# Streaming encoder: fp16 halves of the input rows made in row order and transposed by DMA

### What does this kernel compute?

```python
def _layer(x, ...):                      # x_prompt: 4096 tokens, x_sample: 64; D_MODEL = 1024
    h = _rmsnorm(x, norm_g)              # the rows that this change moves
    u = jnp.einsum('btd,de->bte', h, w_in)              # 1024 -> 11 splits of 256
    a_b, a_c, a_x, a_g, b_v, b_a, b_g, c_u, c_g, x_q, x_g = jnp.split(u, 11, axis=-1)
    y_a = a_b * conv3(a_c * a_x) * silu(a_g)
    z = conv31(b_v * sigmoid(b_a)) + bias               # depthwise, 31 taps
    y_b = silu(layernorm(z)) * silu(b_g)
    y_c = (group_linear(trailing_means(c_u) - c_u) + bias) * scale * silu(c_g)
    y_x = cross_attention(x_q, 256 memory tokens) * silu(x_g)
    return x + concat(y_a, y_b, y_c, y_x) @ w_out       # then a final RMSNorm
```

### What was edited?

From the second chunk on, the row tiles no longer pass through PSUM. ScalarE and VectorE make both fp16 halves in row order, in `row16` and, for the second tile, in the memory that `gm` had; four DMA transposes (two tiles, two halves) then write them into `h_hi` and `h_lo`. The transposes go out on SyncE's queue behind the tenth w_out piece, and the next chunk's first projection waits for them. `xb` is loaded earlier, and the second tile's normalisation moves from the out projection to the last taps. The first chunk's own rows still go through PSUM. `SCRATCH`, an allocation size, goes from 1024 to 512.

```diff
 SLOTS = [... "x_g",
-         "zb", "t0", "t1", "t2", "t3"]
+         "zb"]
+        row16 = sb("row16", [P, 2, D], F16)
+        row16s = [row16, gm[:, :].bitcast(F16).rearrange("p (s d) -> p s d", s=2)]
...
+            def rows_across(rows):                                   # SyncE
+                for t, m in enumerate(rows):
+                    for half, dst in enumerate((h_hi, h_lo)):
+                        sp.dma_start(dst[:, :, t * P:t * P + m], row16s[t][0:m, half, :],
+                                     transpose=True).then_inc(rows_in[t].sem, 16)
...
+                    if q == 4 and x_next is not None and not (type(i) is int and i == 0):
+                        sp.wait_ge(row_lo_ok.sem, row_lo_ok.at(i, 1))
+                        sp.dma_start(xb[:, :], x_next).then_inc(x_in.sem, 16)
...
-                    if q == 8 and x_next is not None:
-                        v = NFIRST - 2 if type(i) is int and i == 0 else i * len(SLOTS) + NFIRST - 2
-                        sp.wait_ge(u_ready.sem, v)
-                        sp.dma_start(xb[:, :], x_next).then_inc(x_in.sem, 16)
-                if x_after is not None:
-                    sp.wait_ge(u_ready.sem, i * len(SLOTS) + NFIRST)
-                    sp.dma_start(xb[0:x_after.shape[0], :], x_after).then_inc(x_in.sem, 16)
+                    if q == 9 and rows:
+                        sp.wait_ge(row_lo_ok.sem, row_lo_ok.at(i, len(rows)))
+                        if x_after is not None:
+                            sp.dma_start(xb[0:x_after.shape[0], :], x_after).then_inc(x_in.sem, 16)
+                        rows_across(rows)
...
                 if name == ORDER[0]:                                 # TensorE, project
-                    pe.wait_ge(h_lo_ok.sem, h_lo_ok.at(i, 4 if n == N else 2))
+                    if type(i) is int and i == 0:
+                        pe.wait_ge(h_lo_ok.sem, 4)
+                    else:
+                        for t, _, _ in tiles(n):
+                            pe.wait_ge(rows_in[t].sem, rows_in[t].at(i, 0))
...
                 z_back(i, n)
-                if nxt:
-                    transposes(i, *nxt[0])
                 out_half(i, n, 0)
-                out_half(i, n, 1, nxt[1] if len(nxt) > 1 else None)
+                out_half(i, n, 1)
...
+            def row_hi(i, j, t, m):                                  # ScalarE
+                act.wait_ge(x_scaled.sem, j + 1)
+                if needed(rows_in[t].at(i, 0)):
+                    act.wait_ge(rows_in[t].sem, rows_in[t].at(i, 0))
+                nc.scalar.activation(row16s[t][0:m, 0, :], xb[0:m, :], ACT.Copy).then_inc(row_hi_ok.sem, 1)
...
                 probs_hi(i, n, 0)
+                if row0:
+                    row_hi(i, *row0)
                 exps(i, n, 1)
...
+                if row1:
+                    squares(row1[0], row1[2], i)
                 probs_hi(i, n, 1)
...
                 scaled_out(i, n, "b_g", gate[:, 0, :, 0:n], ACT.Silu, bg_ok)
+                if row1:
+                    row_hi(i, *row1)
...
+            def row_lo(i, j, t, m):                                  # VectorE
+                dve.wait_ge(row_hi_ok.sem, row_hi_ok.at(i, t + 1))
+                nc.vector.tensor_tensor(row16s[t][0:m, 1, :], xb[0:m, :], row16s[t][0:m, 0, :],
+                                        ALU.subtract).then_inc(row_lo_ok.sem, 1)
...
                 softmax_max(i, n, 1)
+                if row0:
+                    row_lo(i, *row0)
                 taps(i, n, 18, 20)
...
                 probs_lo(i, n, 1)
-                taps(i, n, 23, TB)
+                if row1:
+                    rows_rms(row1[0], row1[2])
+                taps(i, n, 23, 26)
+                if row1:
+                    rows_scale(row1[0], row1[2])
+                taps(i, n, 26, TB)
                 prepare(7)
                 prepare(8)
+                if row1:
+                    row_lo(i, *row1)
...
-                if nxt:
-                    rows_lo(i, nxt[0][4], nxt[0][1], 0, nxt[0][2])
                 for q in range(WST, PIECES):
                     piece_lo(i, q)
-                    if q == KT + 2 and len(nxt) > 1:
-                        rows_rms(nxt[1][0], nxt[1][2])
-                    if q == KT + 5 and len(nxt) > 1:
-                        rows_scale(nxt[1][0], nxt[1][2])
...
-                    if q == KT + 7 and len(nxt) > 1:
-                        rows_lo(i, nxt[1][4], nxt[1][1], 1, nxt[1][2])
```

More of the change, by code:

```diff
@@ L62 @@
     FIRST += [f"w{_n + AHEAD}"] if _n + AHEAD < NG else []
-FIRST += ["zb", "n0", "n1", "n2", "n3"]
+FIRST += ["zb"]
 NFIRST = len(FIRST)
@@ L82 @@
 TINY = 2.0 ** -86
-SCRATCH = 1024
+SCRATCH = 512
 def encoder_program(nc, x_prompt, x_sample, mem_prompt, state_conv_a, state_conv_b, state_pool,
@@ L205, in encoder_program @@
         h_hi_ok, h_lo_ok = signal("h_hi_ok", 4), signal("h_lo_ok", 4)
+        row_hi_ok, row_lo_ok = signal("row_hi_ok", 2), signal("row_lo_ok", 2)
+        rows_in = [signal(f"rows_in{t}", 32) for t in range(2)]
         u_ready = signal("u_ready", len(SLOTS))
@@ L236, in slot @@
             k = SLOTS.index(name)
-            if type(i) is int and i == CHUNKS:
-                return NFIRST + len(SLOTS) * (CHUNKS - 1) - 2 + k + 1, U[(NFIRST - 2 + k) % 3]
-            return (i - 1) * len(SLOTS) + NFIRST + k + 1, U[(NFIRST + k) % 3]
+            return (i - 1) * len(SLOTS) + NFIRST + k + 1, U[(NFIRST + 1 + k) % 3]
         EMPTIED = {"b_a": (sig_ok, 1), "b_v": (glu_ok, 1), "x_q": (q_lo, 1), "c_u": (cu_ok, 1),
@@ L254, in emptied @@
                 name, j = FIRST[n], 0
-                if name[0] == "n":
-                    name, j = "t" + name[1], 1
             else:
                 k = SLOTS.index(name)
[L259 to L264, removed]
+                name, j = (SLOTS[k - 3], i) if k >= 3 else (("x_g", "zb", "c_g")[k], i - 1)
             if name[0] == "t" and name[1:].isdigit():
-                return h_lo_ok.sem, h_lo_ok.at(j, int(name[1]) + 1)
+                return h_lo_ok.sem, int(name[1]) + 1
             s, c = EMPTIED[name]
@@ L349, in store_states, with sync_chunk @@
                 sp.dma_start(a[0, 0], yc[0:HA, 0, :]).then_inc(stored_st.sem, 16)
-            def sync_chunk(i, n, x_here, y_here, x_next, x_after):
+            def rows_across(rows):
[3 more added lines that the diff above has]
+                                     transpose=True).then_inc(rows_in[t].sem, 16)
+            def sync_chunk(i, n, x_here, y_here, x_next, x_after, rows):
                 if type(i) is int and i == 0:
+                    sp.wait_ge(row_lo_ok.sem, 1)
+                    sp.dma_start(xb[:, :], x_next).then_inc(x_in.sem, 16)
                     sp.wait_ge(wlo_ok.sem, FT)
@@ L397, in prompt_chunk @@
                            x_prompt[0, bass.ds(nxt, P), :] if nxt is not None else None,
-                           x_prompt[0, bass.ds(after, P), :] if after is not None else x_sample[0] if nxt is not None else None)
+                           x_prompt[0, bass.ds(after, P), :] if after is not None else x_sample[0] if nxt is not None else None,
+                           [P, P] if nxt is not None else [SAMPLE])
             prompt_chunk(0, [0, P], N + P, 2 * N)
@@ L405, in _ @@
             prompt_chunk(LAST, [LAST * N, LAST * N + P], None, None)
-            sync_chunk(CHUNKS, SAMPLE, [x_sample[0, :, :]], [y_sample[0, :, :]], None, None)
+            sync_chunk(CHUNKS, SAMPLE, [x_sample[0, :, :]], [y_sample[0, :, :]], None, None, [])
             sp.wait_ge(stored_st.sem, 96)
@@ L420, in three, with transposes @@
                 return nc.tensor.matmul(out, a_lo, b_hi, start=False, stop=last)
-            def transposes(i, names, j, rows=xb):
-                m = j[1]
-                pe.wait_ge(x_scaled.sem, j[0] + 1)
+            def transposes(names, j, rows):
+                i, m = 0, P
+                pe.wait_ge(x_scaled.sem, j + 1)
                 for h, name in enumerate(names):
@@ L545, in z_back, with out_half @@
                 ins.then_inc(u_ready.sem, 1)
-            def out_half(i, n, half, nxt=None):
+            def out_half(i, n, half):
                 banks = sps if half == 0 else qps
@@ L564, in out_half @@
                         keys_t(1)
-                    if nxt and a == 5:
-                        transposes(i, *nxt)
             def keys_t(k):
@@ L597, in memory_products, with chunk @@
                     ins.then_inc(kvp.sem, 1)
-            def chunk(i, n, nxt):
+            def chunk(i, n):
                 first = type(i) is int and i == 0
@@ L654, in _ @@
             pe.wait_ge(ident_ok.sem, 2)
-            transposes(0, ("t0", "t1"), (0, P), ob[:, 0])
-            transposes(0, ("t2", "t3"), (1, P), ob[:, 1])
+            transposes(("t0", "t1"), 0, ob[:, 0])
+            transposes(("t2", "t3"), 1, ob[:, 1])
             pe.wait_ge(tiny_ok.sem, 1)
@@ L663, in _ @@
             ins.then_inc(ctr.sem, 1)
```

(75 more changed lines are left out.)

### What did one profiled run look like?

The page is one execution under the profiler, slowest core; times in us unless marked ns, Lnnn a source line. Parts: engine busy times, 40 slices in busy tenths (PEclk is TensorE's granted clock), DMA queues, the critical chain, the costliest instruction groups (busy, mean ns, idle before and its releaser), DMA issues.

```text
span 1625.2 us, 34067 instructions
## 1 busy us (share of the span) xinstructions
PE 1525.6 (94%) x12262; PEld 1322.4 (81%) x12262; DVE 1296.9 (80%) x3323; ACT 682.9 (42%) x1378; POOL 194.9 (12%) x164
## 2 busy tenths in 40 slices
PE   5678999999999999999999999999999999999986
PEld 4567888888888888888888888888888888888875
DVE  6578786968788796978778797978879697878867
ACT  7465434343433335343433435343433534343344
POOL 0011000111111011111110011111101111111100
PEclk9889999999999999999999999999999999999988
DMA  9504303122221402222220412222130322222124
GB/s 284 172 1 131 104 21 117 64 84 77 90 90 40 141 19 89 91 74 87 90 91 19 145 35 84 90 78 90 61 120 19 108 73 84 77 90 85 33 63 145
DMA packets 80868, 140.50 MB, mean 86 GB/s; under 512 B 7114, under 2 KB 32894, under 8 KB 80830
## 3 DMA queue, kind: packets, MB, share of 16 engines
q1 hardware_dynamic: 80829, 140.00, 26.5%
HBM read 122.31 MB, written 17.66 MB: 86 GB/s over the span
## 4 chain that ended last, share of the span: by engine, by line
PE 65%; DVE 19%; issue 10%; ACT 2%; SPq 2%; DMA 1%; DVEq 0%; ACTq 0%
PE u L418 14%; PE u L419 13%; PE u L420 13%; DVE z L1041 7%; PE qps L418 4%; PE qps L420 4%; PE qps L419 4%; PE sps L418 3%; PE sps L420 2%; PE sps L419 2%; PE qps L493 2%; DVE wo_lo L992 2%; DVE h_lo L988 1%; DVE xb L979 1%; SPq L300 1%
## 5 line engine op out<-in xcount | busy, mean ns | idle before, releaser
L418 PE MATMUL u<-h_hi,w_hl 128*128 128x256 f16 (+1 forms) x2992 | 793.2, 271 | 4.0 <-ACT yc L868 2.5
L419 PE MATMUL u<-h_lo,w_hl 128*128 128x256 f16 (+1 forms) x2992 | 792.2, 270 | 0.0
L420 PE MATMUL u<-h_hi,w_hl 128*128 128x256 f16 (+1 forms) x2992 | 791.9, 270 | 0.0
L1041 DVE SCALAR_TENSOR_TENSOR z<-glu,cst,z 128x256 f32<-128x256 f32 (+1 forms) x1020 | 417.3, 481 | 0.0
L418 PEld LDWEIGHTS u<-h_hi,w_hl 128*128 128x128 f16 x2992 | 294.3, 99 | 47.9 <-issue 6.9
L420 PEld LDWEIGHTS u<-h_hi,w_hl 128*128 128x128 f16 x2992 | 294.5, 99 | 33.7
L419 PEld LDWEIGHTS u<-h_lo,w_hl 128*128 128x128 f16 x2992 | 294.5, 99 | 32.9
L701 ACT ACTIVATE gate<-u,inv 128x256 f32<-128x256 f32 (+1 forms) x204 | 83.5, 460 | 216.2 <-PE u L420 216.2
L992 DVE TENSOR_TENSOR wo_lo<-stage,wo_hi 128x512 fp32r<-128x512 f32 x136 | 99.7, 761 | 49.3 <-ACT wo_hi L724 49.3
L418 PE MATMUL sps<-wo_hi,y_hi 128*128 128x512 f32 (+1 forms) x280 | 114.1, 407 | 18.7 <-DVE wo_lo L1083 13.0
L1369 POOL TENSOR_TENSOR sa<-cu 128x540 f32<-128x540 f32 (+1 forms) x17 | 30.7, 1804 | 709.1 <-ACT cu L701 709.1
(11 more groups left out here) (188 smaller groups left out, 2234.4 us busy)
## 6 DMA issues: line engine op xcount, KB each, us to landing
stage<-in_w_out SPq DMA_DIRECT2D x136, 256.0 KB, 5.3
ob<-in_x_prompt SPq DMA_DIRECT2D x34, 512.0 KB, 4.1
probs<-in_w_out SPq DMA_DIRECT2D x68, 256.0 KB, 3.1
out<-ob SPq DMA_DIRECT2D x32, 512.0 KB, 3.1
xb<-in_x_prompt SPq DMA_DIRECT2D x30, 512.0 KB, 4.3
w_hl<-in_w_in SPq DMA_DIRECT2D x20, 512.0 KB, 7.0
sb<-in_w_out SPq DMA_DIRECT2D x34, 256.0 KB, 4.0
sa<-in_w_out SPq DMA_DIRECT2D x34, 256.0 KB, 3.7
```

The costliest lines, as they stand in the source:

```text
L418: nc.tensor.matmul(out, a_hi, b_hi, start=first, stop=False)
L419: nc.tensor.matmul(out, a_hi, b_lo, start=False, stop=False)
L420: return nc.tensor.matmul(out, a_lo, b_hi, start=False, stop=last)
L1041: ins = nc.vector.scalar_tensor_tensor(z[:, c, 0:n], glu[:, c, k:k + n], w, z[:, c, 0:n], ALU.mult, ALU.add)
```

### What were the times without the change?

| | before |
|---|---|
| profiled execution | 1627.34 us, span 1625.2 us |
| TensorE matmul busy | 1525.6 us (94%), granted clock 0.98 |
| VectorE busy | 1296.9 us (80%) |
| ScalarE busy | 682.9 us (42%) |
| identity products on `xb`, L433 | 248, median 273 ns each |
| scaling of a row tile, L979 | 31, median 1284 ns |
| `h_lo` of one row tile, two instructions (L988, from 897.02 us) | 1.27 us |
| TensorE's waits for `probs`, L493 <- L1063 | 29.3 us in 16 waits |
| 22.80 us of out projection (893.8 to 916.6 us) | TensorE 22.58 us busy, VectorE 16.39 us |
| 58.00 us of projections and taps (927 to 985 us) | TensorE 56.07 us busy, VectorE 52.52 us |

### What happened to the run time?

New time over old: 1.0219, so slower.

The changed kernel takes 1662.2 us (median of 4 runs, 1661.82 to 1663.58) against 1626.62 us for the kernel before beside it: a ratio of 1.0219, 95% interval 1.0202 to 1.0237, some 36 us more. The profiled execution has a span of 1660.6 us at a granted clock of 0.979, where the kernel before had 0.980: the clock does not explain the difference.

A forecast was written before the change was run, and what follows sets the result against it. TensorE was taken as the limit, except where VectorE's taps end just ahead of the product needing them. Saving 2.1 us against 2.7 us of stall gave +9 us, late w_out pieces 7 us more: 1642 us, range 1618 to 1705.

The forecast's parts named there:

- VectorE's added work: Before the last tap: 4.3 us more, less 0.4 and 1.2 absorbed; TensorE stalls 2.7 us at the transposes of z.
- TensorE's saving: Ahead of the out projection: two groups of eight identity products removed, 1.06 us each, 2.1 us per chunk off the path.
- The DMA transposes in front of six w_out pieces: On one queue: four of 256 KB, about one us each; at 0.5 us late per chunk, 15 chunks lose 7 us.
- The sum: Per chunk, saving against stall: net +0.6 us, near +9 us over 15 chunks, plus 7 us for late w_out pieces.
- The rival: VectorE's added work hides in TensorE's softmax wait, keeping 2.1 us per chunk: about 1595 us; faster by over 0.2%: 0.19.

### Why the direction was right and the size too small

The forecast was 1642 us, +15 us; measured were +36 us, more than twice that. The main cause of the loss is VectorE: the second row tile's root and scaling and the first tile's low half were moved from the out projection, where VectorE had room, in front of the last convolution tap, on which TensorE waits (2.55 us per chunk). With four idle subtractions at those places in the kernel before, and no other part of the change, the ratio was 1.0245, 39 us more. That cause was foreseen. What made the loss larger than forecast is that the removal of TensorE's products, which was to pay for most of it, paid for little: two more waits behind it, for w_out pieces, took 1.48 us per chunk of the 1.85 us back.

- **VectorE's added work, about 4.3 us against 1.6 us of room, so 2.7 us of stall per chunk.** Right, in mechanism and size. TensorE's chunk grew by 0.68 us at the second attention product and by 1.87 us at the transposes of z, 2.55 us in all, equally in the changed kernel and with the load alone. The split wasn't foreseen: the first tile's low half, the only added work ahead of it, shows already at the attention product.
- **TensorE's saving: two groups of identity products at 1.06 us, 2.1 us per chunk off the path.** This is the step that failed. The products took 1.85 us (1.06 and 0.79; the second group was not read by itself), but the first group filled time in which the fifth w_out piece could not come anyway: ScalarE copies that piece only after the high half of z, behind the layer norm's silu. Without the products the first half of the out projection grew from 11.51 to 12.65 us, so 1.14 us went straight back and 0.71 us were left of the 2.1. With ScalarE's copy of the fifth piece moved ahead of the high half of z, the same half took 11.31 us. Eight products put back at the place of the first group cost nothing measurable (1.0214 with them, 1.0219 without).
- **The DMA transposes in front of six w_out pieces, about a microsecond each, perhaps half a microsecond late per chunk.** The price was too low, and the effect about right by luck. They hold the queue for 8.6 us, not 4 (the piece behind them is the eleventh, which the prediction called the tenth); TensorE loses 0.34 us per chunk, and with the transposes behind the last piece the kernel came to 1.0188, some 5 us better. The delay stayed small because the fifth piece already held TensorE back. When ScalarE copied that piece earlier, TensorE waited for the eleventh piece's load instead: the second half of the out projection rose from 11.33 to 12.30 us, and the time didn't move (1.0229).
- **The sum.** Forecast: -2.1 + 2.7 = +0.6 us per chunk, +9 us, plus about 7 us for the queue. Measured: -1.85 + 2.55 + 1.14 + 0.34 = +2.18 us. With both waits removed, the fifth piece copied first and the transposes behind the last piece, the chunk is 92.72 us against 92.37 before and the launch at 1.0034, 5.5 us over the kernel before (3 to 8 by its interval). That is a little under the +9 us of the first two terms alone. So the term left out is the wait for the fifth piece, and behind it the queue held more than the 0.5 us that it was given (1.42 us, 12.30 against 10.88 us, once the fifth piece came early).
- **The rival, VectorE's work hiding behind TensorE's wait for the softmax, near 1595 us.** It fell: that wait (29.3 us in 16 waits before, 29.1 us after) lies ahead of the added work and stayed what it was.

### What carries over to other kernels?

Work taken from the busiest engine is saved only if its next instruction could start earlier: look at what that instruction, and those a few steps on, wait for, and at when the chain that feeds them starts. Moving work on an engine that isn't the limit has a price where its result is awaited: compare what is moved in with the idle time just ahead of the consumer, not with the engine's busy share. Where two waits stand in a row, removing one may show little or nothing in the time (here 0.31% and nothing, and 1.85% for both); the stage times tell that the wait moved.

### What did the runs show of the hardware?

A DMA transpose of 128 x 1024 fp16 between SBUF tiles holds SyncE's queue longer than the 0.34 us of a plain load of a row tile: 1.25 and 1.31 us in the median, but 4.45 us for the second of each four, wherever the four were put (4.08 and 4.00 us in the median of the two kernels with the transposes behind the last piece). In the one pair of 64 rows the second took 1.27 us. From issue to landing the four took 7.0, 6.6, 3.1 and 2.9 us. Why the second is slow was not tried. DMA packets rose from 80868 to 145315 and the volume from 140.50 to 156.50 MB, so the added packets hold about 250 bytes each in the mean (16.0 MB over 64447).

The Trainium skill, page "DMA: Bandwidth & Descriptors", section "Latency and other measured facts", gives 261 GB/s for a DMA transpose with a non-contiguous middle dimension; an estimate from that page is 1.0 us for 256 KB. The trace doesn't show that rate here, and the measured times decide: single issues hold the queue for 1.25 us and more, and four of them, 1 MB in all, for 8.6 us, the last landing 10.1 us after the first went out (916.19 to 926.33 us).
